# Ten weight remainders of layer 0 made on GpSimd instead of VectorE

## The diff under test

For every second tile from the fourth (u3) to the twenty-second (out1), in layer 0 alone, the subtraction that makes w_lo is taken out of VectorE's program and put into GpSimd's, with the same waits. GpSimd's program then waits for the end of each before it goes on. Three stand before the clearing of Hblk for layer 0, four between that and `prepare(1)`, and three inside `prepare(1)`.

```diff
+POOL_LO = tuple((0, n) for n in range(3, 22, 2))
...
             def lo_part(l, n):
 
+                if (l, n) in POOL_LO:
+                    return
                 unit = DENSE[n]
                 dve.wait_ge(hi_done, l * len(DENSE) + n + 1)
...
             nc.gpsimd.memset(Toep[:, 0:8, :], 0.0).then_inc(zeros_set, 1)
             pool.wait_ge(zeros_set, 5)
 
+            def lo_part(n):
+
+                unit, old = DENSE[n], DENSE[n - HL]
+                pool.wait_ge(hi_done, n + 1)
+                pool.wait_ge(*proj.ready(0, f"glu{2 * int(old[3:]) + 1}" if old.startswith("glu") else old))
+                tt(w_lo[:, n % HL, :], place(0, unit), w_hi[:, n % HL, :].bitcast(F32), ALU.subtract)\
+                    .then_inc(used_of(0, unit), 1)
+                pool.wait_ge(used_of(0, unit), uses_at(0, unit))
+
...
                     own(nc.gpsimd.tensor_copy(Bblk[rows, :, :, h, :], Bbar[rows]))
 
+                for n in (17, 19, 21):
+                    lo_part(n)
                 pool.wait_ge(mix_ready, l * 7)
...
+            lo_part(3)
+            lo_part(5)
+            lo_part(7)
             state_zeros(0)
+            pool.wait_ge(hblk_zero, 2)
+            for n in (9, 11, 13, 15):
+                lo_part(n)
             for l in range(1, DEPTH):
                 prepare(l)
                 state_zeros(l)
```

## What the kernel has to compute

```python
h = rms_norm(x, norm_g) * (1.0 + scale) + shift
proj = h @ w_in                                   # 1024 -> 2304
q, k, v, za, u, zs = jnp.split(proj, SPLIT_IDX, axis=-1)
ya = attend(q, k, v, sinks)
ys, hT_re, hT_im = s5_branch(u, ..., w_glu, b_glu) # holds y @ w_glu, 512 -> 512
mix = jnp.concatenate([ya * jax.nn.silu(za), ys * jax.nn.silu(zs)], axis=-1)
x = x + gate * (mix @ w_out)                      # 1024 -> 1024
```

## The kernel as it stood

| | value |
|---|---|
| median of 3 runs | 404.81 us (400.01 to 406.49) |
| span of the profiled execution | 399.0 us |
| TensorE matmul busy | 359.9 us (90%) |
| VectorE busy | 316.1 us (79%) |
| ScalarE busy | 197.2 us (49%) |
| GpSimd busy | 64.8 us (16%) |
| w_lo on VectorE (line 1702), all 50 in the trace | 63.0 us, 1.259 us each |
| 60 to 80 us: TensorE, VectorE, GpSimd busy | 20.00, 19.50, 0.00 us |
| 120 to 140 us: TensorE, VectorE, GpSimd busy | 17.09, 19.01, 4.15 us |
| 200 to 230 us: TensorE, VectorE, GpSimd busy | 27.21, 26.90, 27.44 us |

### Its profile

One profiled execution on the slowest core, in us unless ns is written; L12 is line 12 of the kernel. 1 busy time (PEld: TensorE's weight loads), 2 busy tenths in 40 slices (PEclk: granted clock), 3 DMA queues, 4 the chain that ended last, 5 costly groups with the idle time before them and its releaser, 6 DMA issues. The chain is left out here.

```text
span 399.0 us, 8243 instructions
## 1 busy us (share of the span) xinstructions
PE 359.9 (90%) x3122; PEld 313.2 (79%) x3122; DVE 316.1 (79%) x676; ACT 197.2 (49%) x423; POOL 64.8 (16%) x58
## 2 busy tenths in 40 slices
PE   0997589998999799999999759999999999899993
PEld 0462379987979597977989758999997988779992
DVE  1648889977899958898599876889699589976863
ACT  2365255365463117787335556427633177863432
POOL 3200000020000370000499800000000000002430
PEclk9999969999999899999999959999999999999998
DMA  8999826799839966953995072391998279522303
GB/s 247 292 349 369 203 60 229 244 169 204 264 101 267 268 176 168 352 125 92 294 301 103 2 235 67 91 167 46 287 176 214 45 202 334 142 64 59 100 2 131
DMA packets 125125, 72.27 MB, mean 181 GB/s; under 512 B 63385, under 2 KB 111605, under 8 KB 124990
## 3 DMA queue, kind: packets, MB, share of 16 engines
q1 hardware_dynamic: 111118, 65.05, 61.3%
q10 hardware_dynamic: 13968, 6.69, 7.3%
HBM read 64.74 MB, written 6.59 MB: 179 GB/s over the span
## 5 line engine op out<-in xcount | busy, mean ns | idle before, releaser
L691 PE MATMUL bank<-h_hi,w_hi 128*128 128x320 f32 x448 | 138.6, 322 | 13.0 <-DVE h_lo L1906 10.7
L691 PE MATMUL bank<-h_lo,w_hi 128*128 128x320 f32 x448 | 134.4, 312 | 0.0
L691 PEld LDWEIGHTS bank<-h_hi,w_hi 128*128 128x128 f32 x448 | 85.6, 191 | 21.0 <-issue 12.4
L691 PEld LDWEIGHTS bank<-h_lo,w_hi 128*128 128x128 f32 x448 | 85.7, 191 | 0.2
L691 PE MATMUL bank<-h_hi,w_lo 128*128 128x320 f32 x448 | 81.8, 312 | 0.0
L1702 DVE TENSOR_TENSOR w_lo<-raw,w_hi 128x1024 fp32r<-128x1024 f32 x50 | 63.0, 1259 | 10.7 <-ACT w_hi L1272 10.4
L691 PEld LDWEIGHTS bank<-h_hi,w_lo 128*128 128x128 f32 x448 | 70.9, 191 | 0.0
L1272 ACT ACTIVATE w_hi<-raw 128x1024 fp32r<-128x1024 f32 x50 | 52.7, 1053 | 31.0 <-DMA raw<-in_w_in 16.9
L2304 POOL TENSOR_TENSOR ga<-xT,fing 128x320 f32<-128x320 f32 x4 | 6.5, 1632 | 141.8 <-DVE xT L2185 141.8
L1452 ACT ACTIVATE R<-R,sm 128x128 f32<-128x128 f32 (+2 forms) x40 | 17.7, 443 | 9.6 <-issue 5.7
L691 PE MATMUL bank<-R,Gm 128*128 128x96 f32 x128 | 17.4, 297 | 3.8 <-DVE R L2039 3.8
(11 more groups left out here) (321 smaller groups left out, 638.1 us busy)
## 6 DMA issues: line engine op xcount, KB each, us to landing
R<-in_w_ada SPq DMA_DIRECT2D x34, 512.0 KB, 6.6
raw<-in_w_in SPq DMA_DIRECT2D x32, 256.0 KB, 5.9
raw<-in_w_in SPq DMA_DIRECT2D x14, 512.0 KB, 6.2
raw<-in_w_out SPq DMA_DIRECT2D x32, 128.0 KB, 3.6
raw<-in_w_out SPq DMA_DIRECT2D x16, 256.0 KB, 4.0
raw<-in_w_ada SPq DMA_DIRECT2D x4, 512.0 KB, 8.2
R<-in_w_in SPq DMA_DIRECT2D x4, 512.0 KB, 11.4
raw<-in_w_glu SPq DMA_DIRECT2D x4, 512.0 KB, 4.4
```

The lines of the kernel that those rows point to most:

```text
L691: return nc.tensor.matmul(out_, lhsT, rhs, start=start, stop=stop, skip_group_check=free)
```

## Measured

The kernel now needs 2.4% more time.

| | before | after |
|---|---|---|
| median, first measurement | 403.98 us (4 runs, 400.01 to 406.49) | 412.03 us (4 runs, 411.47 to 414.20) |
| ratio, with its 95% interval | | 1.0236 (1.0162 to 1.0309) |
| median, second measurement, with more runs | 403.46 us (29 runs, 398.15 to 408.79) | 408.71 us (6 runs, 404.80 to 410.93) |
| ratio, with its 95% interval | | 1.0133 (1.0066 to 1.0200) |
| span of the profiled execution | 399.0 us | 410.3 us |

The change makes the kernel slower, by 5 to 8 us. Medians here are over all executions, while a ratio and its interval are formed from the fast executions alone (those within 1.5% of the fastest of the same kernel), so a ratio can differ a little from the quotient of two medians.

The account below looks back on a forecast made before the run. TensorE was taken to set the pace in layer 0, with one long wait, 2.9 us, for VectorE's copy into Hblk. From 404.8 us, less 2.45 saved plus 1.0 contention, came about 403.4 us, range 399 to 407.5.

Parts of the forecast that it names:

- nearly all off the path: Layer 0: ten subtractions of about 1.23 us, 12.3 us in all, leave VectorE, nearly all without effect on the kernel's time.
- the size and the reach of the contention: VectorE and GpSimd running together: one overlap can cost VectorE what it saved; 1 us allowed, only in the stretch that counts.
- the stretch of VectorE work before the copy of the states into Hblk: Layer 0, from VectorE's last wait for TensorE at 101.6 us to line 2039: about 1.4 us gained.
- the 2.45 us that left it: Two moved subtractions, at 117.05 and 124.98 us: at most this much of TensorE's 2.9 us wait can go.
- The estimate of GpSimd's own time: GpSimd's subtraction of 1024 columns in layer 0: 2.1 us alone and up to 4.2 us contended.
- The two-buffer scheme: Layer 0 remainders: GpSimd is late for none, since each has the time of a whole tile before its third pass.
- The wait for the copy into Hblk: Line 2039, layer 0: TensorE's one long wait from 55 to 225 us, 2.9 us; at most 2.45 us can go.
- The strongest way to the other side: Layer 0: holds of some 2.1 us delay VectorE's chain, line 2039's wait grows, gates slip; about 408 us, no separate chance.

## Afterwards

### Why the prediction was wrong

The prediction said that ten subtractions of VectorE lie nearly all off the path, that two of them stand in the VectorE work that TensorE waits for, that GpSimd's work would slow that stretch by 1 us, and that the kernel would take 403.4 us with a range of 399 to 407.5. It took 412.03 us, and 408.71 in a second measurement.

**The main cause.** While a GpSimd subtraction runs, VectorE's next instruction with two inputs in SBUF does not run. It was lengthened by 1.8 to 2.2 us in eight of the ten places, whether it had 512 columns or 32. Ten moved subtractions took about 12.3 us from VectorE and gave it 18.8 us of holds: its busy time was 321.0 us with them, 316.1 us before the change, and 302.2 us when GpSimd only cleared the same buffers for as long. That last kernel took 401.04 us against 404.70 for the kernel before (ratio 0.988), where the changed one had 1.024 and 1.013. VectorE thus came later to everything that TensorE waits for.

**The step that failed: the size and the reach of the contention.** I had read the right rows. A GpSimd instruction had taken 2.09 us in place of 1.07 and a VectorE subtraction 2.35 in place of 1.22, and I wrote that one hold can cost as much as the move saves. The sum then allowed 1 us for the stretch of VectorE work before the copy of the states into Hblk. Two holds stood in it, which measured 1.91 and 2.20 us, 4.1 together. Against the 2.45 us that left it, the stretch became 1.8 us longer, not 1.4 us shorter: from VectorE's wait for TensorE at the fourth rope to the copy into Hblk it went from 32.3 us (101.58 to 133.85) to 34.1 us (105.80 to 139.89). The estimate of GpSimd's own time was 2.1 us alone and up to 4.2 contended; it took 2.35 alone and 3.35 at most.

**The other half: what was taken to be off the path.** The prediction counted only the stretch in which TensorE was already waiting. But VectorE was already 4.2 us late when it entered that stretch, of the 6.0 us at its end (0.8 us of this stood between the two traces before the first moved subtraction). From 59 to 83 us VectorE had worked without a pause (19.50 of 20 us busy from 60 to 80) while TensorE waited for nothing, which I took for slack. It was slack of about 2.1 us, an estimate from what follows. Three holds, less the two remainders that had stood there, brought VectorE 4 us late to the remainder of q2 (the third weight tile after the first moved one), and TensorE waited 1.9 us for that and 1.0 us for matrices made just before. With those three tiles moved alone the kernel took 409.01 us against 403.11, ratio 1.013; with the first two of them alone 405.97 against 403.46, ratio 1.004, and no wait for the remainder; with the seven others alone 404.66 against 403.46, ratio 1.008, and there TensorE waited up to 1.7 us at a time for the gates.

**What held.** The two-buffer scheme did leave GpSimd's remainders enough time: none of the lists of TensorE's waits after the change names one of them. The wait for the copy into Hblk shrank from 2.9 to 1.9 us, but only because TensorE itself came later: the copy began 6.0 us later than before. The strongest way to the other side, that GpSimd slows VectorE by some 2.1 us each where it is busy throughout, was right in the mechanism and in the price. It looked for the damage in a longer wait at that copy, which did not come, and in later gates, which did (1.8 us). It named 408 us, which is 0.8% above 404.8 and just outside the stated range; no chance was given to it by itself, and slower by over 2% had 0.04.

**What stays open.** By the start of GpSimd's work on the matrices of layer 1, the two traces after the change were 3.3 and 2.6 us behind their counterparts before it (198.28 to 194.97, 198.32 to 195.70). The rest, 8 and 5.3 us, is lost behind that, mostly in layer 1, in which no instruction was changed. Both traces after show there the same longer wait of TensorE at the copy into Hblk, 2.7 and 2.6 us where the two before have 0.9 and 1.0, and a lower granted clock behind it. Windows of after, 40 us around that place (TensorE busy, its clock, DMA share, GB/s), and the same windows of the second trace before:

```profile
280.00:320.00 40.00, 36.73 (x296) 0.93 0.79 180
```

```profile
280.00:320.00 40.00, 38.94 (x569) 1.00 0.81 185
```

At the lower of its two levels, 1.2 in place of 2.4 GHz, for a part of the window, TensorE lost about 0.07 x 40 = 2.8 us (an estimate from these rows), after the longer wait. VectorE had waited longer for w_hi in that stretch, 6.7 us against 4.1. With three or seven tiles moved the wait at the copy was 1.2 and 1.0 us. From 225 to 255 us, too, the granted clock was 0.77 in both traces after and 0.83 in both before; but it was also 0.77 in the kernel with GpSimd's subtractions cut to eight columns, which holds VectorE for next to nothing.

That this part comes from the holds is not shown. From GpSimd's clearing of Hblk for layer 1 to the end it took 181.2 and 180.2 us after the change and 173.1 and 174.8 before it. It took 176.9 with clearings in place of the subtractions and 177.7 with eight columns, neither of which holds VectorE for long, and 176.6 with the subtractions in four pieces, which do. So about 2 to 5 us of this loss come with the move even without holds, or by the chance of single executions, which is 2 us even for the unchanged kernel; the other 2.5 to 4.5 us go with the whole subtractions in the traces there are. By what chain ten holds in layer 0 could make layer 1 slower was not found.

### What to carry to other kernels

Before work is moved from VectorE to an idle GpSimd, look in the trace for a place where the two already run together and take the whole duration of the GpSimd instruction as VectorE's loss, at every instance. The move can pay only if that duration is less than what it takes from VectorE, or if VectorE is idle or reads at most one input from SBUF while GpSimd runs; no version that makes all the remainders was shown to be faster here. Look for the cost in the busy time and in the durations of VectorE's instructions, since a hold is not listed as a wait. Time in which the bottleneck engine waits for nothing is not unlimited slack for the engines that feed it: find how late the next thing they deliver may be. If the work must go to GpSimd, short instructions with VectorE's turns between them cost less where one late instruction would hurt.

### What the runs showed of the hardware

- A GpSimd subtraction holds a VectorE instruction with two inputs in SBUF until it ends, whatever the size of the held instruction: an operation of 32 columns went from 0.21 to 2.41 us, one of 512 from 0.69 to 2.85 us.
- A VectorE reduction with one input in SBUF was not held by it: 0.95 us beside GpSimd's subtraction, 0.94 without.
- Cut into four, the holds were 0.43 to 0.54 us each on four VectorE instructions in turn.
- A GpSimd clearing, which only writes, held nothing (VectorE 0.69 us beside it and alone). A one-input copy on GpSimd did hold VectorE (1.41 for 0.69 us).
- GpSimd is held in the same way: its 1024-column subtraction took 2.35 us alone and up to 3.35 us when it was issued during a VectorE instruction.
- A GpSimd subtraction of 1024 columns takes 2.35 us undisturbed where VectorE takes 1.22, so the hold is longer than the saving wherever VectorE is busy with instructions that it can hold.
